# First layer front end: vector c loaded alone first, two ada halves in another area, tokens 2 to 7 earlier, the first q/k product reordered

### What does this kernel compute?

```python
c_act = jax.nn.silu(c)
mod = c_act @ w_ada[l] + b_ada[l]
sh1, sc1, g1, sh2, sc2, g2 = [m[:, None, :] for m in jnp.split(mod, 6, axis=-1)]
h = rms_norm(x, norm1_gain[l]) * (1.0 + sc1) + sh1
proj = h @ w_in[l]                      # 2,576 columns: u, v, q, k, v, r, a_low
y_a = sgu_mixer(gelu(proj[u]), gelu(proj[v]), ...)          # w_s masked causal per chunk of 128
y_b = gla_mixer(proj[q], proj[k], proj[v], proj[r], ...)    # gated linear attention, chunks of 64
x = x + g1 * (jnp.concatenate([y_a, y_b], axis=-1) @ w_out[l])
h2 = rms_norm(x, norm2_gain[l]) * (1.0 + sc2) + sh2
x = x + g2 * hier_moe(h2, ...)          # 32 SwiGLU experts, top 2
return rms_norm(x, final_gain)
```

### What was edited?

The load of c goes first on ScalarE's queue, and its exponential is made before the six other small loads are issued; VectorE's first `take` waits for those instead. Halves 3 and 4 of `w_ada` go to `prepared`, the area in which the transposed token tiles are later written. SyncE issues the load of tokens 2 to 7 right after `w_a`, ahead of the other small constants and with no wait; weight group 1 waits for two ada sums, not four. ScalarE makes the squares of tiles 2 to 4 after the first `hT_high` and those of tiles 5 to 7 after the second `take_alow`. TensorE makes column groups 0 and 1 of the first q/k product ahead of the transposes of tile 2, group 2 ahead of the transposes of tile 3, and the spatial transposes in between; ScalarE's copy of the latter moves behind `take_qk(0)`. VectorE makes the low part of the second half of weight group 0 after the first `modulate_xT`.

```diff
         ada_bufs = [ada_0[:, :, :], w1_raw[:, :, :],
-                    rows_flat[:, 0:EW].rearrange("p (k n) -> p k n", k=KT),
-                    rows_flat[:, EW:2 * EW].rearrange("p (k n) -> p k n", k=KT)]
+                    prepared[:, 0:EW].rearrange("p (k n) -> p k n", k=KT),
+                    prepared[:, EW:2 * EW].rearrange("p (k n) -> p k n", k=KT)]
...
                 sp.dma_start(w_a[:, :, :], win_v[:, :, C_A:P_IN]).then_inc(wa_in, 16)
+            sp.dma_start(rows[:, 2:NT, :], x[0, 2 * P:NT * P, :].rearrange("(i p) n -> p i n", p=P)).then_inc(xa_in[2], 16)
+            sp.dma_start(ws_raw[:, :, :], a_w_s[0, :, :, :].rearrange("h t s -> t h s")).then_inc(const_in, 16)
...
-            sp.wait_ge(ada_sum, N_EARLY)
-            sp.dma_start(rows[:, 2:NT, :], x[0, 2 * P:NT * P, :].rearrange("(i p) n -> p i n", p=P)).then_inc(xa_in[2], 16)
+            sp.wait_ge(ada_sum, 2)
             group(1)
...
             spread(1)
-            spatial_transposes()
             x_transposes(1)
             for p in range(NT // 2):
                 alow(2 * p)
                 alow(2 * p + 1)
-                if p < NT // 2 - 1:
+                if 0 < p < NT // 2 - 1:
                     x_transposes(2 * p + 2)
...
                 qk_columns(p, 0)
                 qk_columns(p, 1)
+                if p == 0:
+                    x_transposes(2)
+                    qk_columns(0, 2)
+                    spatial_transposes()
+                    x_transposes(3)
+                    qk_columns(0, 3).then_inc(qk_mm, 1)
+                    continue
...
             act.dma_start(cT[:, :], c.rearrange("a (p k) -> (a p) k", k=KT)).then_inc(norms_in, 16)
+            act.wait_ge(norms_in, 16)
+            act.wait_ge(consts_made, 1)
+            f(cE[:, :], cT[:, :], ACT.Exp, scale=-1.0).then_inc(act_done, 1)
+            chain.n += 1
...
-            act.wait_ge(norms_in, 16 * 7)
-            act.wait_ge(consts_made, 1)
-            f(cE[:, :], cT[:, :], ACT.Exp, scale=-1.0).then_inc(act_done, 1)
-            chain.n += 1
...
-            act.wait_ge(ws_mm, 1)
-            f(wsT[:, :, :].rearrange("p h t -> p (h t)"), OB[:, :], ACT.Copy).then_inc(o_ev, 1)
             hT_high(0)
+            for i in (2, 3, 4):
+                squares(i)
             take_alow(0)
             hT_high(1)
             take_alow(1)
+            for i in (5, 6, 7):
+                squares(i)
             x_norms_left()
...
+                if p == 0:
+                    act.wait_ge(ws_mm, 1)
+                    f(wsT[:, :, :].rearrange("p h t -> p (h t)"), OB[:, :], ACT.Copy).then_inc(o_ev, 1)
                 if p in (0, 1):
                     group_high(1, p)
...
                 dve.wait_ge(ada_spread, piece + 1)
+                if piece == 0:
+                    dve.wait_ge(norms_in, 16 * 7)
...
             group_low(0, 0)
-            group_low(0, 1)
             take(1)
             modulate_xT(0)
+            group_low(0, 1)
             modulate_xT(1)
```

More of the change, by code:

```diff
@@ L473, in _ @@
                 sp.dma_start(w_a[:, :, :], win_v[:, :, C_A:P_IN]).then_inc(wa_in, 16)
+            sp.dma_start(rows[:, 2:NT, :], x[0, 2 * P:NT * P, :].rearrange("(i p) n -> p i n", p=P)).then_inc(xa_in[2], 16)
+            sp.dma_start(ws_raw[:, :, :], a_w_s[0, :, :, :].rearrange("h t s -> t h s")).then_inc(const_in, 16)
+            with nc.allow_non_contiguous_dma(reason="small constants"):
                 sp.dma_start(bal[:, :], b_b_alpha[0, :].rearrange("(c p) -> p c", p=P)).then_inc(const_in, 16)
@@ L476, in _ @@
             sp.dma_start(wal[:, :], b_w_alpha[0, :, :]).then_inc(const_in, 16)
-            sp.dma_start(ws_raw[:, :, :], a_w_s[0, :, :, :].rearrange("h t s -> t h s")).then_inc(const_in, 16)
             sp.dma_start(vgb, a_v_gain[0, :].partition_broadcast(P)).then_inc(const_in, 16)
             sp.dma_start(ogb, b_out_gain[0, :].partition_broadcast(P)).then_inc(const_in, 16)
-            sp.wait_ge(ada_sum, N_EARLY)
-            sp.dma_start(rows[:, 2:NT, :], x[0, 2 * P:NT * P, :].rearrange("(i p) n -> p i n", p=P)).then_inc(xa_in[2], 16)
+            sp.wait_ge(ada_sum, 2)
             group(1)
@@ L1014, in x_norm, with squares @@
                 rstd(ss1[:, i:i + 1], rs1[:, i:i + 1], D).then_inc(rs1_made, 1)
+            def squares(i):
+                if i == 2:
+                    act.wait_ge(xa_in[2], 16)
+                link(f(junk[:, :], xa[i], ACT.Square, accum_out=ss1[:, i:i + 1]))
             def x_norms_left():
-                act.wait_ge(xa_in[2], 16)
-                for i in range(2, NT):
-                    link(f(junk[:, :], xa[i], ACT.Square, accum_out=ss1[:, i:i + 1]))
                 rstd(ss1[:, 2:NT], rs1[:, 2:NT], D).then_inc(rs1_made, 1)
```

### What does the profiler show before the change?

The page is one execution under the profiler, slowest core; times in us unless marked ns, Lnnn a source line. Parts: engine busy times, 40 slices in busy tenths (PEclk is TensorE's granted clock), DMA queues, the critical chain, the costliest instruction groups (busy, mean ns, idle before and its releaser), DMA issues.

```text
span 1300.7 us, 15717 instructions
## 1 busy us (share of the span) xinstructions
PE 1124.1 (86%) x5468; PEld 937.8 (72%) x5468; DVE 950.5 (73%) x1239; ACT 843.5 (65%) x1103; POOL 204.8 (16%) x158
## 2 busy tenths in 40 slices
PE   0599999999898999725999999999999999999920
PEld 0489777778776878724888888888888888888820
DVE  5664465552666566682899999999999999999728
ACT  2522556688931224505888888888888888888616
POOL 1020000000000000001223322333223332231022
PEclk9999989899998899757999999999999999999965
DMA  9672101003173553612899999999999999999667
GB/s 347 202 195 66 66 1 66 1 2 130 65 259 118 206 210 146 246 61 98 315 390 396 396 388 388 385 387 400 392 381 386 385 387 385 375 390 369 252 244 305
DMA packets 77583, 330.92 MB, mean 254 GB/s; under 512 B 13522, under 2 KB 14050, under 8 KB 50660
## 3 DMA queue, kind: packets, MB, share of 16 engines
q1 hardware_dynamic: 59732, 278.41, 56.4%
q0 software_dynamic: 10608, 29.37, 6.8%
q10 hardware_dynamic: 7200, 22.58, 4.3%
HBM read 300.97 MB, written 39.32 MB: 262 GB/s over the span
## 4 chain that ended last, share of the span: by engine, by line
PE 58%; DVE 26%; ACT 8%; issue 4%; DMA 3%; ACTq 0%; POOL 0%; DVEq 0%; POOLq 0%
PE PJ L915 30%; PE PJ L729 15%; DVE expert_weights_low L1539 12%; DVE rows_T_low L1733 3%; PE PJ L707 3%; ACT silu L1217 2%; DVE ada_sums L1349 1%; PE SC L698 1%; DVE mix_gain_rows L1349 1%; PE SC L915 1%; PE OB L819 1%; DMA mixer_work<-in_w_ada 1%; PE SC L753 1%; DVE combine_tiles L1822 1%; ACT L995 1%
## 5 line engine op out<-in xcount | busy, mean ns | idle before, releaser
L1539 DVE TENSOR_TENSOR expert_weights_low<-expert_weights,expert_weights_high 128x2048 fp32r<-128x2048 f32 x210 | 470.9, 2283 | 11.1 <-ACT expert_weights_high L1199 11.1
L1199 ACT ACTIVATE expert_weights_high<-expert_weights 128x2048 fp32r<-128x2048 f32 x210 | 389.8, 1906 | 47.8 <-DVE expert_out L1747 33.9
L915 PE MATMUL PJ<-expert_weights_high,rows_T_high 128*128 128x512 f32 x560 | 223.6, 399 | 15.8 <-DVE rows_T_low L1733 15.6
L915 PE MATMUL PJ<-expert_weights_low,rows_T_high 128*128 128x512 f32 x560 | 220.0, 393 | 0.0
L915 PE MATMUL PJ<-expert_weights_high,rows_T_low 128*128 128x512 f32 x560 | 219.6, 392 | 0.0
L915 PEld LDWEIGHTS PJ<-expert_weights_high,rows_T_high 128*128 128x128 f32 x560 | 106.1, 190 | 43.7 <-issue 12.1
L1207 ACT ACTIVATE rows_T<-T,sh,a 128x128 f32<-128x128 f32 x280 | 101.4, 467 | 39.2 <-PE T L907 39.2
L915 PEld LDWEIGHTS PJ<-expert_weights_high,rows_T_low 128*128 128x128 f32 x560 | 106.1, 190 | 22.5
L915 PEld LDWEIGHTS PJ<-expert_weights_low,rows_T_high 128*128 128x128 f32 x560 | 106.2, 190 | 21.0
L915 PE MATMUL SC<-expert_weights_high,hidden_T_high 128*128 128x512 f32 x280 | 113.2, 404 | 7.0 <-DVE expert_weights_low L1539 7.0
L915 PE MATMUL SC<-expert_weights_high,hidden_T_low 128*128 128x512 f32 x280 | 110.5, 395 | 0.0
(11 more groups left out here) (299 smaller groups left out, 1896.5 us busy)
## 6 DMA issues: line engine op xcount, KB each, us to landing
expert_weights<-in_w SPq DMA_DIRECT2D x210, 1024.0 KB, 7.5
expert_out_scratch<-expert_out ACTq DMA_DIRECT2D x34, 512.0 KB, 7.9
mixer_work<-in_w_ada SPq DMA_DIRECT2D x8, 2048.0 KB, 9.2
expert_out_scratch<-zeros POOLq DMA_DIRECT2D x4, 2048.0 KB, 15.6
even_weights<-in_w_in SPq DMA_DIRECT2D x6, 1024.0 KB, 7.2
mixer_rows<-in_w_ada SPq DMA_DIRECT2D x2, 2048.0 KB, 18.4
odd_weights<-in_w_in SPq DMA_DIRECT2D x4, 1024.0 KB, 10.7
mixer_rows<-in_x POOLq DMA_DIRECT2D x8, 512.0 KB, 4.3
```

What stands on the lines that cost most here:

```text
L915: last = mm(acc[:, :], lhs[:, k, :], rhs[:, k, cols], start=(k == 0 and m == 0), stop=(k == k_tiles - 1 and m == 2))
L1199: f(w_hi[:, n, half], raw[:, n, half], ACT.Copy).then_inc(hi_made[n], 1)
L1539: tt(w_lo[:, n, half], raw[:, n, half], w_hi[:, n, half].bitcast(F32), ALU.subtract).then_inc(lo_made[n], 1)
```

### How fast was the old version?

| what | value |
| --- | --- |
| median of three runs | 1303.35 us (1303.0 to 1306.29) |
| the profiled execution, its time | 1302.46 us |
| its span | 1300.7 us |
| mean granted TensorE clock | 0.934 |
| PE busy | 1124.1 us (86%) |
| DVE busy | 950.5 us (73%) |
| ACT busy | 843.5 us (65%) |

### Did it help?

The kernel now needs 0.66% less time.

| | before | changed |
| --- | --- | --- |
| median | 1303.35 us (5 runs, 1302.92 to 1306.86) | 1296.05 us (5 runs, 1292.23 to 1298.26) |
| ratio to before | 1 | 0.9934 (95% interval 0.9916 to 0.9952) |
| profiled execution, its span | 1300.7 us | 1296.5 us |
| mean granted TensorE clock | 0.934 | 0.934 |

The medians are 7.3 us apart; the ratio of 0.9934 stands for 8.6 us, and its interval for a gain of 6.3 to 10.9 us. The profile of the changed kernel is of the slowest of its five executions (1298.26 us), so its span shows less gain than the medians. The profile's 40 slices after the change, in the same form as those of before, differ mostly in the first three: TensorE is busy for 7 tenths of the second slice where it was for 5.

A forecast was written before the change was run, and what follows sets the result against it. The first 70 us were taken as bound by a chain through VectorE and ScalarE with TensorE waiting; 8.4 + 3.5 - 1.5 = 10.4 us gained, so 1293 us, range 1289.5 to 1297 us.

The forecast's parts named there:

- Step one: Start of the front: ada products begin about 10.5 us instead of 15.09, about 4.3 us gained up to the first modulated tile.
- Step two: Scaling that began at 66.34 us starts near 58, 8.4 us sooner, with three squares and both low-rank copies earlier.
- Step three: First q/k product: one column group behind the second tile's modulation, 2.9 us not 5.75, and 0.6 us less waiting: 3.5 us.
- The allowance of 0.5 us for the spatial copy ahead of weight group 1: Counted against the gain: the spatial copy now lies ahead of the high part of weight group 1, 0.5 us.
- What is won in front is carried to the end: From 67 to 134 us TensorE is nearly full, so the front's gain should be carried to the end.
- The way to the other side that I named: Weight group 1, behind 3 MB of tokens and constants, lands late; ScalarE waits past 90 us; kernel ends near 1308 us.

### Why was the prediction right in its end and wrong in one of its steps?

The median of 1296.05 us lies near the upper end of the predicted range, 1289.5 to 1297 us; the forecast was a gain of 10.4 us, and 7.3 us was measured between the medians (6.3 to 10.9 us by the interval). That the time fell into the range in spite of the step that failed is owed to the width of the range. In what follows, tile 1 and tile 2 are the second and third of the eight token tiles, and the first v product is the first product of weight group 1, at 135.98 us before and 127.76 us after the change. Each kernel that is named has one profile, and the fronts of two profiles differ by up to 1 us without any cause in the edit.

*The main cause of the gain.* The first v product begins 8.2 us earlier, because four things in front of it came forward together: c, the load of tokens 2 to 7, three of their squares, and column groups of the first q/k product. With c's exponential alone put back behind the six other small loads, it began at 131.56 us: an early c is worth 3.8 us. With the load of tokens 2 to 7 alone put back behind the multiply-adds of all four early `w_ada` halves, it began at 131.69: 3.9 us. With the squares behind the low-rank copies and TensorE's order as before, both at once, it began at 131.67: 3.9 us. The three overlap, since the squares can move ahead only when the tokens are there.

*Step one: the multiply-adds of `w_ada` can begin when the first weights land, near 10.5 us, and the first modulated tile comes 4.3 us sooner.* Right. They began at 10.54 us, and the modulation at 40.95 us instead of 45.36, 4.4 us sooner. The 4 KB of c landed 1.6 us after its issue; what it had waited for in the kernel before, the last of the bias columns, issued by 4.53 us, landed at 12.36. The Trainium skill, DMA: Bandwidth & Descriptors, section Issuing engines are not separate DMA queues, says that transfers started by different engines run on the same 16 DMA engines and interleave. The trace is in keeping with it: the small load on ScalarE's queue took 7.8 us while SyncE's queue was moving `w_ada`.

*Step two: scaling of tile 2 starts 8.4 us sooner.* Right in mechanism and nearly in size: 8.0 us, at 58.35 us, with three squares of 1.2 us left in front of it. The two parts that the step names, 4.3 us and three squares of 1.2 us out of the way, add up to 7.9 us and not to 8.4.

*Step three: one column group instead of two behind the last transposes is worth 2.9 us, and 0.6 us of waiting goes as well, 3.5 us together; gaps with a lower clock cost some 1 us.* This step failed. From the scaling of tile 2 to the end of the first q/k product the kernel gained 0.7 us, not 2.5. The wait went nearly as said: the last transposes begin 9.0 us behind the scaling of tile 2 and not 9.5. What failed is the price of the clock: the last column group's 24 matmuls were priced at 2.9 us, a rate read at full clock, and the allowance was too small. The new order moves work out of the stretch just ahead of the last transposes, so TensorE stood idle from 63.6 to 67.36 us, and the granted clock went from 1.00 to 0.50. The transposes took 1.94 us and the 24 matmuls 4.48 us, 6.4 us together, where the transposes and 48 matmuls had taken 6.65 us before (0.90 and 5.75). With TensorE's old order put back alone, the transposes took 1.04 us and 48 matmuls 5.75 us, and the product ended 0.3 us sooner, though its scaling of tile 2 was 0.7 us ahead. With 28 matmuls that nobody reads added into that stretch, the clock stayed at 1.00, the transposes took 1.15 us, and the first v product began 2.4 us earlier, at 125.38 us; the median was 1291.6 us. So the clock took 2.4 us at this place, where 1 us had been allowed. That 1.4 us is the larger part of the 2.2 us by which the forecast was too high at the front (10.4 against 8.2 us); 0.4 us more is in step two. The Trainium skill, TensorE: Matmul & The Clock Gate, section Part 1: The HAM clock gate, has the array's clock at half rate when it is idle or has been, and at full rate after sustained work. In this stretch the trace agrees: 0.50 after the idle stretch, 1.00 from 73 us on, and 1.00 throughout where the stretch was filled.

*The order was not worthless in itself.* With the squares late, the new order was worth 2.9 us (131.67 against 128.73 us at the first v product); with the squares early, it was worth 0.4 us, counted from the scaling of tile 2, which is less than two fronts differ by. And with the old order the early squares were worth 4.2 us (131.67 against 127.49), with the new one 1.0 us. The lengths say where the low clock falls. With the new order and late squares it falls on the transposes of tile 2 and the third column group, which have slack. With the old order it falls on the transposes of tile 2 and the beginning of the first two column groups, which took 1.97 and 6.31 us with early squares and 1.97 and 7.49 us with late ones; two groups at full clock took 5.75. With the new order and early squares it falls on the last transposes and the last column group, right in the chain. That this accounts for why the parts do not add up is worked out from these lengths; only the 2.4 us of the last case was tried by itself.

*The allowance of 0.5 us for the spatial copy ahead of weight group 1.* Right: the shift went from 8.69 us at the first q/k product to 8.22 us behind the copy.

*What is won in front is carried to the end.* Right up to the first v product and beyond it: the shift was 8.2 us at 111 and at 228 us of the kernel before. The profiled execution then ended only 4.2 us sooner. That is not a cost that the change has been shown to bring: the medians are 7.3 us apart, and the profiled execution is the slowest of the changed kernel's five. The stretch from the first v product to the first expert rows took 455.3 us in the profile of before and 458.3 us in that of the changed kernel, but 455.5 us with order and squares undone, and 461.3 us in the profile with the filled stretch, the slowest execution of the kernel with the lowest median of all. Within it the granted clock falls to 0.50 for some microseconds several times, also while TensorE is full: from 266 to 270 us of the changed kernel it was busy for 4.00 of 4.00 us at 0.50, and in the 4 us from 258 us on, ahead of the fall, for 3.21. There the trace does not agree with the rule cited above from the Trainium skill, and the measurement decides. How much falls differs from one execution of the same kernel to the next: the seven of the kernel with the filled stretch took 1289.42 us at a mean clock of 0.943 and 1298.71 us at 0.932. What sets the moment of these falls was not tried and stays open; it is why one profile's total of 4.2 us is a worse measure here than the 8.2 us at the first v product or the ratio of medians.

*The way to the other side that I named*, weight group 1 landing late behind the tokens, did not happen: VectorE and ScalarE took its high and low parts straight behind the copies, as before.

### What carries over to other kernels?

Price work that is moved behind a wait at the clock that it will find there, not at the one of the row it was read from: TensorE waited for 3.8 us here, went from 2.4 to 1.2 GHz in the wait, and 24 matmuls cost 4.48 us instead of 2.9. Moving work forward on TensorE may only open the next idle stretch; filling that stretch with matmuls that nobody reads gave 2.4 us at the first v product. Judge a change at the front by the same instruction's start in both traces, since in the rest of an execution the clock falls differently each time, and that is several microseconds. And undo parts together as well as one by one: the squares and the order, undone alone, seemed worth 1.0 and -0.3 us.

### What did the runs show of the hardware that I had not expected?

The early squares and the new order, undone one at a time, cost 1.0 and -0.3 us at the first v product, and undone together 3.9 us. The low clock behind the idle stretch, which costs 2.4 us when both are in place, is the larger part of that difference.

The same 3 MB load took 10.2 us in the kernel before (issued at 39.51 us) and 13.4 us in the changed kernel with that load put back late (issued at 35.56 us). The traces differ in what was in flight: before, the load was issued 4.0 us behind the last of the small constants (35.48 us), in the other kernel 0.5 us behind it (35.08 us), and from 35 to 39 us the DMA engines there moved 100 to 129 GB/s, against some 400 GB/s from 41 us on. That the constants in front made up the 3 us is argued from this and was not tried.

The granted clock fell to 0.50 for 4 us in a stretch in which TensorE was busy all the time, and seven executions of one kernel spread over 9.3 us, with a mean clock from 0.943 in the fastest to 0.932 in the slowest.

A granted clock of 1.00 ahead of the first fall in a trace is not to be taken for full speed. In the changed kernel it stands at 1.00 from the start, with TensorE idle for most of the first 30 us, yet the transposes of tile 1 took 1.95 us and the 16 low-rank matmuls of tile 0 took 3.48 us. The eight transposes of another tile took 1.94 us at 0.50 behind the idle stretch and 1.15 us at 1.00 where it was filled, and the 16 low-rank matmuls of the next three tiles took 1.86 to 1.94 us at 1.00. So these first lengths look like the low clock, in the kernel before (1.95 and 3.54 us) as in the changed one.
